# A two-layer hybrid backbone: the attention stage issues its scores in twos

## The chip, the cores and the metric

One Trainium2 chip, 8 cores on two dies. All cores run the same program on their own two context sequences and one latent sequence. The time is that of the slowest core, in microseconds (us) on the device.

## The reference

Two layers; in each the normalised input goes through one projection whose columns feed three mixers: a bidirectional mLSTM, attention and a Fourier mixing. Their gated sum is projected back, and a SwiGLU network follows. The part in which the change lies:

```python
def _attend(q, k, v):          # 8 query heads, 4 key/value heads of 64
    ...
        s = jnp.einsum('bqhgd,bkhd->bhgqk', qi, k, preferred_element_type=jnp.float32) * scale
        p = jax.nn.softmax(s, axis=-1).astype(v.dtype)
        return jnp.einsum('bhgqk,bkhd->bqhgd', p, v)
...
    lf_f = jax.nn.log_sigmoid(lf_f)              # forget gates of the mLSTM
    qk = jax.nn.silu(_short_conv(jnp.concatenate([qm, km], axis=-1), conv_w))
...
    y = jnp.fft.fft2(ug, axes=(1, 3), norm='ortho').real
...
    merged = g_a * (attn @ w_pa) + g_m * (hm @ w_pm) + g_f * (fo @ w_pf)
```

## The kernel before

Each engine has a program of its own; semaphores join them. A layer is: projection of queries, keys and values; the attention stage; the mLSTM core; the merge; the output projection; the SwiGLU network. A core holds 1536 tokens, 512 of context and 1024 latent.

**Attention in units.** `AITEMS` are 16 items (a sweep of queries times a key/value head). The first 8 have one unit each (256 queries, two key chunks of 128), the last 8 have ten units each (512 queries, one key chunk). That makes `NU` = 88 units. For unit u TensorE computes the scores of two heads (`scores(u)`, line 1178). The two heads lie in the two halves of the rows (64 each), so two matmuls run beside each other. They go to banks 0 and 1 for even u, 2 and 3 for odd u. ScalarE takes the exponential of both banks in one instruction, 128x1024, into `PT[u % 4]` (`exps(u)`, line 1599). TensorE then multiplies these with the values, eight matmuls of 65 columns, accumulating in banks 4 and 5 (`values(u)`, line 1192). At an item's end VectorE divides (`finish`, lines 1979 and 1986), and the next item's first values wait for that (`a_nm`).

**Side groups.** Between units TensorE does other matmuls, the side groups, into banks 6 and 7 in turns. `_attention_sides` lays them out once, by costs and expected bank times; the change leaves this table as it is. A full group is two halves of four 512-column matmuls, often in two units. Kinds:

- `ab`, `fe`, `fo`, `fp`: the Fourier mixing (lines 1144, 1152, 1160; outputs ABt, thm, foT)
- `vo`: values and output gate of the mLSTM (line 1124; Vm and, through tanh on line 1688, thv)
- `cv`: the projection for the short convolution (line 1132; cvp, cvs). ScalarE copies it with the middle tap, VectorE adds the two outer taps from the bank (line 2059) and frees the bank; then a silu through tanh (line 1650)
- `gf`, `pf`: Fourier gates and projection (lines 1101, 1116; gfb)
- `at`, `kt`, `tr`: transposes (lines 1073, 1081, 1085; attnT)
- `slab`: a piece of the modulation (line 985; modT)

A group's start waits until the group before it on its bank is copied (`s_free`). ScalarE copies most kinds, VectorE frees `fo`, `pf`, `slab` and `cv`.

**The order on each engine is fixed by u.** TensorE: scores(u+2), values(u), side groups of u; when unit u is the first of an item, its side groups come ahead of its values. ScalarE and VectorE: at step u the exponential of u, then the tasks that `_attention_tasks` put there. A side group that ends in unit u is copied at step u + `LAG` = u + 2. ScalarE also takes the logarithm of the forget gates in three steps behind exponentials 0, 1 and 2 (`act_logf`: absolute value line 1624, exponential 1628, logarithm 1630), and behind exponential 31 (`W_AT`) the exponentials of the decay (`act_decay`, lines 1637 and 1638), which wait for rows that VectorE computes.

ScalarE's functions live in tables; a table load (ACT_TABLE_LOAD) stands ahead of an instruction whose function the loaded table lacks. These loads are put in when the program is compiled.

Of the kernel before, what the change touches and what calls it, by code (L numbers as in the profile page):

```python
# [79 lines left out]
NU = len(UNITS)  # L80
# [27 lines left out]
LAG = 2  # L108
# [134 lines left out]
def the(l, kind, *args):  # L243
    return next(it for it in SIDES if it.l == l and it.kind == kind and it.args == args)
# [6 lines left out]
def _attention_tasks(l):  # L251

    act, dve = {}, {}

    def put(table, u, what):
        table.setdefault(u, []).append(what)

    for u in range(NU):
        for it, half in A_SIDE[l][u]:
            if half == 0:  # L260
                continue
            a = u + LAG
            if it.kind == "slab":
                put(dve, u + 1, ("slab", it))
                continue
            if it.kind in ("fo", "pf"):
                put(dve, u + 1, (it.kind, it))
                continue
            put(act, a, (it.kind, it))
            if it.kind == "vo":  # L270
                put(dve, a + 1, ("vo", it))
            elif it.kind == "cv":
                c, nt = it.args
                put(dve, u + 1, ("cv", it))
                for p in ([0], [], [1, 2])[nt]:
                    put(act, a + 3, ("silu", c, p))
                    put(dve, a + 4, ("silu", c, p))
    return act, dve


# [63 lines left out]
class Kernel:  # L344
# [712 lines left out]
    def pe_side(self, pe, l, it, half):  # L1057

        bank = self.banks[it.bank]
        if half in (0, None) and it.n >= 1:  # L1060
            pe.wait_ge(self.s_free[it.bank], it.n)
        ks = range(8) if half is None else range(4 * half, 4 * half + 4)
        if it.kind == "slab":
            w = ("ada",) + it.args
            self.pe_weight(pe, w)
            self.pe_ada(pe, self.w_view(w, 512), bank[:, 0:8], self.s_full[it.bank])
            return
        if it.kind == "at":
            sw, lt = it.args
            pe.wait_ge(self.a_nm, len(AITEMS) * l + 4 * sw + 4)  # L1070
            tbv = bank[:].bitcast(BF16).rearrange("p (i c) -> p i c", c=128)
            for c in range(4):
                mm = pe.transpose(out=tbv[:, c, :], in_=self.atok[sw % 2][:, lt, c * 128:(c + 1) * 128], identity=self.identb[:])
        elif it.kind == "kt":
            g = it.args[0]
            pe.wait_ge(self.c_km, 12 * (l + 1))
            tbv = bank[:].bitcast(BF16).rearrange("p (i c) -> p i c", c=128)
            for t in range(4):
                for pr in range(2):
                    tok = slice((4 * g + t) * 128, (4 * g + t + 1) * 128)  # L1080
                    mm = pe.transpose(out=tbv[:, 2 * t + pr, :], in_=self.qkmT[:, 2 + pr, tok], identity=self.identb[:])
        elif it.kind == "tr":
            pe.wait_ge(self.g_neg, l + 1)
            for t in range(8) if it.args[0] == 0 else range(8, 12):
                mm = pe.transpose(out=bank[:, (t % 8) * 64:(t % 8) * 64 + 64], in_=self.gf[0:64, t * 128:(t + 1) * 128],
                                  identity=self.identf[0:64, 0:64])
        elif it.kind == "rows":
            nt = it.args[0]
            pe.wait_ge(self.g_w, l + 1)
            for k in ks:  # L1090
                mm = pe.matmul(bank[:], lhsT=self.wgb[:, k, :], rhs=self.hT[:, nt, k, :], start=(k == 0),
                               stop=(k == 7))
        elif it.kind in ("gf", "ga"):
            n, = it.args
            j, nt = PARTS[n]
            w = ("wg", l, it.kind[1], j // 4)
            if n % 12 == 0 and half in (0, None):
                self.pe_weight(pe, w)
            wv = self.w_view(w, 512)
            for k in ks:  # L1100
                mm = pe.matmul(bank[:], lhsT=wv[:, k, (j % 4) * 128:(j % 4 + 1) * 128], rhs=self.hT[:, nt, k, :], start=(k == 0),  # L1101
                               stop=(k == 7))
        elif it.kind in ("pf", "pa"):
            n, = it.args
            j, nt = PARTS[n]
            if it.kind == "pf":
                nk, src, wv = 2, self.foT, self.wpf
                if n == 0:
                    pe.wait_ge(self.d_pf, 16 * (l + 1))
            else:  # L1110
                nk, src = 4, self.attnT
                wv = self.wb[WTAB["wpa", l][0]][:].rearrange("p (k c) -> p k c", c=1024)
                if n == 0:
                    self.pe_weight(pe, ("wpa", l))
            for k in range(nk):
                mm = pe.matmul(bank[:], lhsT=wv[:, k, j * 128:(j + 1) * 128], rhs=src[:, k, nt * 512:(nt + 1) * 512],  # L1116
                               start=(k == 0), stop=(k == nk - 1))
        elif it.kind == "vo":
            t = it.args[0]
            wv = self.w_view(("wvo", l), 512)  # L1120
            if t == 0:
                self.pe_weight(pe, ("wvo", l))
            for k in ks:
                mm = pe.matmul(bank[:], lhsT=self.hc(k, t), rhs=wv[:, k, :], start=(k == 0), stop=(k == 7))  # L1124
        elif it.kind in ("cv", "u"):
            c, nt = it.args
            w = ("wqk" if it.kind == "cv" else "wfu", l)
            wv = self.w_view(w, 512 if it.kind == "cv" else 256)
            if (c, nt) == (0, 0 if it.kind == "cv" else ORD[0]):
                self.pe_weight(pe, w)  # L1130
            for k in ks:
                mm = pe.matmul(bank[:], lhsT=wv[:, k, c * 128:(c + 1) * 128], rhs=self.hT[:, nt, k, :],  # L1132
                               start=(k == 0), stop=(k == 7))
        elif it.kind == "ab":
            t = it.args[0]
            if t == 0:
                pe.wait_ge(self.d_bd, 16)

            tok = slice(t * 128, (t + 1) * 128)
            if t >= 4:  # L1140
                s0 = 512 + 256 * ((t - 4) % 4) + (t - 4) // 4
                tok = slice(s0, s0 + 255, 2)
            for c in range(2):
                mm = pe.matmul(bank[:, c * 256:(c + 1) * 256], lhsT=self.uT[:, c, tok], rhs=self.bd[:, 0:256], start=True, stop=True)
        elif it.kind in ("fe", "fo"):
            c, p = it.args[0], 0 if it.kind == "fe" else 4
            if (it.kind, c) == ("fe", 0) and half in (0, None):
                for cs in range(2):
                    self.pe_weight(pe, ("dft", l, cs))
            for n in ks:  # L1150
                cs, tc = n // 4, p + n % 4
                mm = pe.matmul(bank[:], lhsT=self.ABt[:, 4 + tc, c * 256 + cs * 128:c * 256 + cs * 128 + 128],  # L1152
                               rhs=self.w_view(("dft", l, cs), 512)[:, tc, :], start=(n == 0), stop=(n == 7))
        elif it.kind == "fp":
            seq, c = it.args
            if (seq, c) == (0, 0):
                pe.wait_ge(self.d_dft, 16)
            for n in range(4):
                cs, tc = n // 2, n % 2
                mm = pe.matmul(bank[:, 0:256], lhsT=self.ABt[:, 2 * seq + tc, c * 256 + cs * 128:c * 256 + cs * 128 + 128],  # L1160
                               rhs=self.dft256[:, cs, tc, :], start=(n == 0), stop=(n == 3))
        if half in (1, None):
            mm.then_inc(self.s_full[it.bank], 1)

    def pe_attention(self, pe, l):
        banks = self.banks
# [33 lines left out]
        pe.wait_ge(self.q_qT, 14 * (l + 1))  # L1200
        pe.wait_ge(self.q_on, l + 1)
        pe.wait_ge(self.d_vc, 32 * (l + 1))
        scores(0)
        scores(1)
        for u in range(NU):

            if u + 2 < NU:
                scores(u + 2)
            if UNITS[u][1] == 0:
                for it, half in A_SIDE[l][u]:  # L1210
                    self.pe_side(pe, l, it, half)
            values(u)
            if UNITS[u][1] != 0:
                for it, half in A_SIDE[l][u]:
                    self.pe_side(pe, l, it, half)
        for it in A_TAIL[l]:
            self.pe_side(pe, l, it, None)

# [373 lines left out]
    def act_attention(self, act, l):  # L1592
# [13 lines left out]
        for u in range(max(NU, 1 + max(A_TASKS[l][0]))):  # L1606
            if u < NU:
                exps(u)
            if u < 3:
                self.act_logf(act, l, u)  # L1610
            if u == W_AT:
                self.act_decay(act, l)
            for what in A_TASKS[l][0].get(u, []):
# [805 lines left out]
```

## Time and profile before

| | us |
|---|---|
| median of 3 runs (lowest, highest) | 1818.62 (1817.13, 1932.85) |
| profiled execution, time | 1822.17 |
| profiled execution, span of the slowest core (core 3) | 1820.6 |
| spans of the other cores | 1808.8 to 1818.4 |
| mean granted clock of core 3 | 0.965 |
| attention stage of the first layer | 150 to 384 |
| attention stage of the second layer | 1034 to 1236 |

A granted clock of 1.00 is TensorE at 2.4 GHz, 0.50 at 1.2 GHz. In the rows "bank" stands for any accumulation bank and "wb" for a weight buffer. A number in square brackets at a row's end is the idle time of the engine ahead of the row and what released it. Starts are microseconds from the span's start.

### The profile page before, as it was taken

The page shows a single profiled execution, that of the slowest core. Times are in us where ns is not written, and L with a number is a line of the kernel's source. Part 1 is how long each engine was busy: PE and PEld are TensorE (multiplying, and loading weights), DVE is VectorE, ACT ScalarE, POOL GpSimd, SP SyncE. Part 2 cuts the span into 40 slices and gives each one's busy share as a digit, 9 for nine tenths or more (in the row PEclk, how much of TensorE's full clock was granted, in tenths as well). Part 3 has the DMA queues.
Part 4 walks back from the last instruction along what each step waited for, and adds up shares of the span by engine and source line. Part 5 has one row for each costly group of instructions (what it writes and reads, how often), then busy time and mean ns, then how long its engine had stood idle before and what let it go on. Part 6 is the DMA issues. An engine that isn't in the chain of part 4 may idle for free.

```text
span 1820.6 us, 29621 instructions; the slowest of 8 cores (1808.8 to 1820.6 us)
## 1 busy us (share of the span) xinstructions
PE 1671.0 (92%) x10584; PEld 785.1 (43%) x10584; DVE 692.8 (38%) x1121; ACT 734.5 (40%) x1176; POOL 414.3 (23%) x443
## 2 busy tenths in 40 slices
PE   5687888899899999999998798898999999999999
PEld 4243434344444444444443343344444434444454
DVE  2573742345535221121228465333553531221111
ACT  4557766633426311111335676663342631111111
POOL 1281100036561011111016500003656101100100
PEclk8698999989999999999999999998999999999999
DMA  9936595881566199888171414158146529351812
GB/s 225 139 137 95 66 145 91 142 225 37 62 175 71 22 118 133 104 98 75 47 153 24 69 28 60 47 116 214 43 60 178 67 26 102 49 61 17 94 52 58
DMA packets 196957, 169.59 MB, mean 93 GB/s; under 512 B 57984, under 2 KB 184320, under 8 KB 194256
## 3 DMA queue, kind: packets, MB, share of 16 engines
q0 software_dynamic: 153072, 95.59, 43.2%
q1 hardware_dynamic: 43744, 72.11, 12.7%
q8 instruction: 89, 1.46, 0.3%
q14 instruction: 52, 0.43, 0.1%
HBM read 229.08 MB, written 34.19 MB: 145 GB/s over the span
## 4 chain that ended last, share of the span: by engine, by line
PE 80%; DVE 5%; issue 5%; ACT 5%; POOL 3%; DMA 1%; another core or an unknown queue 0%; DVEq 0%; ACTq 0%; SPq 0%; POOLq 0%
PE bank L1413 25%; PE bank L1441 13%; PE bank L1101 9%; PE bank L1386 4%; PE bank L1355 4%; PE bank L1116 3%; PE bank L1178 3%; PE bank L1192 3%; PE bank L1132 3%; PE bank L1124 3%; PE bank L1347 1%; PE bank L979 1%; DMA xtmp<-xin 1%; PE bank L985 1%; PE bank L1152 1%
## 5 line engine op out<-in xcount | busy, mean ns | idle before, releaser
L1413 PE MATMUL bank<-hT,wb 128*128 128x512 bf16 x2112 | 462.2, 381 | 6.7 <-DVE hid L2278 6.7
L1413 PEld LDWEIGHTS bank<-hT,wb 128*128 128x128 bf16 x2112 | 206.6, 98 | 257.5 <-issue 13.8
L1441 PE MATMUL bank<-hid,f2w 128*128 128x512 bf16 x1056 | 235.4, 379 | 1.0 <-DVE modT L1877 1.0
L2278 DVE TENSOR_TENSOR hid<-bank,fsl 128x512 bf16<-128x512 f32 x132 | 91.1, 692 | 365.7 <-ACT fsl L1817 365.7
L1817 ACT ACTIVATE fsl<-bank 128x512 bf16<-128x512 f32 x132 | 78.7, 598 | 372.8 <-PE bank L1413 371.9
L1599 ACT ACTIVATE PT<-bank 128x1024 bf16<-128x1024 f32 x176 | 180.4, 1025 | 85.2 <-PE bank L1178 84.5
L1101 PE MATMUL bank<-hT,wb 128*128 128x512 bf16 x768 | 191.8, 388 | 19.2 <-DVE gfb L2020 5.5
L1441 PEld LDWEIGHTS bank<-hid,f2w 128*128 128x128 bf16 x1056 | 103.3, 98 | 120.5 <-issue 1.0
L1494 ACT ACTIVATE nsq<-xT 128x512 bf16<-128x512 f32 x96 | 59.3, 629 | 143.1 <-DVE xT L2289 90.7
L1101 PEld LDWEIGHTS bank<-hT,wb 128*128 128x128 bf16 x768 | 70.1, 99 | 101.1 <-issue 30.5
L2289 DVE SCALAR_TENSOR_TENSOR xT<-bank,modT,xT 128x512 f32<-128x512 f32 x48 | 36.0, 751 | 196.5 <-PE bank L1441 196.5
L795 POOL DMA_DIRECT2D wb<-w_f x44 | 38.7, 888 | 312.1 <-PE bank L1413 267.3
L1386 PE MATMUL bank<-merged,wb 128*128 128x512 bf16 x384 | 90.0, 379 | 3.2 <-DVE prm L2257 3.2
L1355 PE MATMUL bank<-hT,wb 128*128 128x512 bf16 x384 | 91.4, 384 | 0.0
L743 POOL DMA_DIRECT2D wb<-w_in x22 | 20.2, 924 | 289.7 <-PE bank L1441 98.0
L1132 PE MATMUL bank<-hT,wb 128*128 128x512 bf16 x288 | 73.6, 388 | 5.4 <-ACT foT L1720 5.4
L1178 PE MATMUL bank<-qT,kT 64*128 64x512 bf16 (+1 forms) x384 | 71.4, 386 | 7.3 <-ACT PT L1599 4.2
L1192 PEld LDWEIGHTS bank<-Vaug,PT 128*128 128x128 bf16 x1408 | 57.5, 100 | 43.8 <-issue 37.1
L1192 PE MATMUL bank<-Vaug,PT 128*128 128x65 bf16 x1408 | 75.5, 198 | 0.3 <-DVE atok L1986 0.3
L933 POOL TENSOR_TENSOR merged<-part,prm 128x512 bf16<-128x512 f32 x48 | 60.7, 1265 | 51.3 <-DVE prm L2257 50.1
L1903 DVE TENSOR_TENSOR ntmp<-xT,nrs 128x512 f32<-128x512 f32 x80 | 62.1, 796 | 19.9 <-ACT nrs L1509 16.6
L911 POOL TENSOR_TENSOR part<-part,gab 128x512 f32<-128x512 f32 x48 | 60.3, 1266 | 28.2 <-DVE gab L2020 28.2
(208 smaller groups left out, 2135.7 us busy)
## 6 DMA issues: line engine op xcount, KB each, us to landing
wb<-w_f POOLq DMA_DIRECT2D x44, 512.0 KB, 9.1
wb<-w_in POOLq DMA_DIRECT2D x20, 1024.0 KB, 13.7
wb<-w_ada POOLq DMA_DIRECT2D x20, 1024.0 KB, 15.3
xs<-xT SPq DMA_DIRECT2D x6, 2048.0 KB, 6.8
fsc<-gfb SPq DMA_DIRECT2D x48, 256.0 KB, 4.4
part<-fsc SPq DMA_DIRECT2D x8, 1536.0 KB, 11.6
xT<-xs SPq DMA_DIRECT2D x6, 2048.0 KB, 17.3
f2w<-w_f POOLq DMA_DIRECT2D x16, 704.0 KB, 16.7
```

The lines of the kernel that those rows point to most:

```text
L1101: mm = pe.matmul(bank[:], lhsT=wv[:, k, (j % 4) * 128:(j % 4 + 1) * 128], rhs=self.hT[:, nt, k, :], start=(k == 0), stop=(k == 7))
L1132: mm = pe.matmul(bank[:], lhsT=wv[:, k, c * 128:(c + 1) * 128], rhs=self.hT[:, nt, k, :], start=(k == 0), stop=(k == 7))
L1178: mm = pe.matmul(banks[2 * (u % 2) + e][:, c * LB:(c + 1) * LB], lhsT=self.kT2[e * 64:e * 64 + 64, g, k0:k0 + 128], rhs=self.qT[e * 64:e * ...
L1192: mm = pe.matmul(banks[4 + e][:, lt * 65:(lt + 1) * 65], lhsT=self.PT[u % 4][:, e, c * LB + lt * 128:c * LB + (lt + 1) * 128], rhs=self.Va ...
L1355: mm = pe.matmul(bank[:], lhsT=gv[:, k, (j % 4) * 128:(j % 4 + 1) * 128], rhs=self.hT[:, nt, k, :], start=(k == 0), stop=(k == 7))
L1386: mm = pe.matmul(banks[g % 6][:], lhsT=wov[:, k, (j % 4) * 128:(j % 4 + 1) * 128], rhs=self.merged[:, PARTS.index((k, nt)), 0, :], start=( ...
L1413: mm = pe.matmul(banks[(2 * i + gv) % 6][:], lhsT=wv[:, k, c0:c0 + 128], rhs=self.hT[:, nt, k, :], start=(k == 0), stop=(k == 7))
L1441: mm = pe.matmul(banks[FBANK[g % 5]][:], lhsT=self.f2w[j][:, k, :], rhs=self.hid[:, k, nt * 512:(nt + 1) * 512], start=(k == 0), stop=(k = ...
L1599: act.activation(out=self.PT[u % 4][:].rearrange("p e x -> p (e x)"), in_=self.pairs[u % 2][:], func=AF.Exp, scale=0.125).then_inc(self.a_ ...
L1817: act.activation(out=self.fsl[i % 2][:], in_=self.banks[(2 * i) % 6][:], func=AF.Silu).then_inc(self.h_sl, 1)
L1903: dve.tensor_tensor(out=self.scaled(ni, o, k)[:], in0=self.xc(k, block_of(ni, o)), in1=self.nrs_of(ni, o)[:], op=ALU.mult).then_inc(self.n ...
L2278: dve.tensor_tensor(out=self.hid[:, j, nt * 512:(nt + 1) * 512], in0=self.banks[(2 * i + 1) % 6][:], in1=self.fsl[i % 2][:], op=ALU.mult). ...
```

## The change

TensorE takes the units in pairs p, p+1 (p even): scores of p+2 and p+3, then values and side groups of p, then those of p+1. The side groups of unit 0 come ahead of everything, behind the first two score groups. Copies of side groups of both units of a pair stand behind the exponential of p+3; the silus move by one step more. The logarithm's three steps are behind exponentials 1, 3 and 5. `pe_channels` adds waits of the Fourier groups for the copies of the `ab` groups that they read.

```diff
@@ _attention_tasks
-            a = u + LAG
+            a = (u | 1) + LAG
...
-                    put(act, a + 3, ("silu", c, p))
-                    put(dve, a + 4, ("silu", c, p))
+                    put(act, a + 4, ("silu", c, p))
+                    put(dve, a + 5, ("silu", c, p))
@@ pe_side
         elif it.kind in ("fe", "fo"):
             c, p = it.args[0], 0 if it.kind == "fe" else 4
+            if c == 0 and half in (0, None):
+                self.pe_channels(pe, l, range(4 + p, 8 + p))
...
             if (seq, c) == (0, 0):
                 pe.wait_ge(self.d_dft, 16)
+                self.pe_channels(pe, l, range(4))
...
+    def pe_channels(self, pe, l, tiles):
+        for t in tiles:
+            ab = the(l, "ab", t)
+            pe.wait_ge(self.s_free[ab.bank], ab.n + 1)
@@ pe_attention
+        def sides(u):
+            for it, half in A_SIDE[l][u]:
+                self.pe_side(pe, l, it, half)
+
         scores(0)
         scores(1)
-        for u in range(NU):
-
-            if u + 2 < NU:
-                scores(u + 2)
-            if UNITS[u][1] == 0:
-                for it, half in A_SIDE[l][u]:
-                    self.pe_side(pe, l, it, half)
-            values(u)
-            if UNITS[u][1] != 0:
-                for it, half in A_SIDE[l][u]:
-                    self.pe_side(pe, l, it, half)
+        sides(0)
+        for p in range(0, NU, 2):
+            if p + 2 < NU:
+                scores(p + 2)
+                scores(p + 3)
+            for u in (p, p + 1):
+                first = UNITS[u][1] == 0
+                if first and u > 0:
+                    sides(u)
+                values(u)
+                if not first:
+                    sides(u)
@@ act_attention
-            if u < 3:
-                self.act_logf(act, l, u)
+            if u in (1, 3, 5):
+                self.act_logf(act, l, u // 2)
```

The order of TensorE at units 32 to 35 of a layer, where one bank is used by two groups of one unit (line 1160 is `fp`, 1132 is `cv`; bank3 in these rows is the pair of banks 6 and 7, bank2 that of 4 and 5, bank0 and bank1 those of the scores). Before:

```order
L1178 MATMUL bank0<-qT_100,kT2_101 128x512 x2
L1192 MATMUL bank2<-Vaug_102,PT0_125 128x65 x8
L1160 MATMUL bank3<-dft256_50,ABt_147 128x256 x4
L1132 MATMUL bank3<-hT_59,wb3_58 128x512 x4
L1178 MATMUL bank1<-qT_100,kT2_101 128x512 x2
L1192 MATMUL bank2<-Vaug_102,PT1_126 128x65 x8
L1132 MATMUL bank3<-hT_59,wb3_58 128x512 x4
```

And now, with the line numbers of the changed kernel (1186 scores, 1200 values, 1163 `fp`):

```order
L1186 MATMUL bank0<-qT_100,kT2_101 128x512 x2
L1186 MATMUL bank1<-qT_100,kT2_101 128x512 x2
L1200 MATMUL bank2<-Vaug_102,PT0_125 128x65 x8
L1163 MATMUL bank3<-dft256_50,ABt_147 128x256 x4
L1132 MATMUL bank3<-hT_59,wb3_58 128x512 x4
L1200 MATMUL bank2<-Vaug_102,PT1_126 128x65 x8
L1132 MATMUL bank3<-hT_59,wb3_58 128x512 x4
```

The second unit's scores moved ahead of the first unit's values and side groups; the rest kept its order.

ScalarE at exponentials 34 to 36, which copies those groups (`fp` to foT, `cv` to cvs, then the silu input thc). Before:

```order
L1599 ACTIVATE PT2_127<-bank0 128x1024
L1720 CAST foT_150<-bank3 128x256
L1599 ACTIVATE PT3_128<-bank1 128x1024
L1699 ACTIVATE cvs_131<-bank3,cwh_54 128x512
L1599 ACTIVATE PT0_125<-bank0 128x1024
L1650 ACTIVATE thc0_142<-cvp_132 128x512
L1720 CAST foT_150<-bank3 128x256
L1599 ACTIVATE PT1_126<-bank1 128x1024
```

And now (1612 is the exponential, 1733 the foT copy, 1712 the cvs copy, 1663 the silu input):

```order
L1612 ACTIVATE PT2_127<-bank0 128x1024
L1612 ACTIVATE PT3_128<-bank1 128x1024
L1733 CAST foT_150<-bank3 128x256
L1712 ACTIVATE cvs_131<-bank3,cwh_54 128x512
L1612 ACTIVATE PT0_125<-bank0 128x1024
L1612 ACTIVATE PT1_126<-bank1 128x1024
L1663 ACTIVATE thc0_142<-cvp_132 128x512
L1733 CAST foT_150<-bank3 128x256
```

The foT copies moved behind the second exponential of their pair.

ScalarE at the start of the stage. Before:

```order
L1599 ACTIVATE PT0_125<-bank0 128x1024
L1624 ACTIVATE t1_140<-gf_105 64x1536
L1599 ACTIVATE PT1_126<-bank1 128x1024
L1628 ACTIVATE t1_140<-t1_140 64x1536
L1599 ACTIVATE PT2_127<-bank0 128x1024
L1630 ACTIVATE t1_140<-t1_140,pv_43 64x1536
L1701 CAST ABt_147<-bank3 128x512
L1599 ACTIVATE PT3_128<-bank1 128x1024
L1684 ACTIVATE Vm_136<-bank3 128x4x64
L1688 ACTIVATE thv0_133<-bank3 128x256
```

And now (1637, 1641 and 1643 are the logarithm's steps, 1714 the ABt copy, 1697 and 1701 Vm and thv):

```order
L1612 ACTIVATE PT0_125<-bank0 128x1024
L1612 ACTIVATE PT1_126<-bank1 128x1024
L1637 ACTIVATE t1_140<-gf_105 64x1536
L1612 ACTIVATE PT2_127<-bank0 128x1024
L1612 ACTIVATE PT3_128<-bank1 128x1024
L1641 ACTIVATE t1_140<-t1_140 64x1536
L1714 CAST ABt_147<-bank3 128x512
L1697 ACTIVATE Vm_136<-bank3 128x4x64
L1701 ACTIVATE thv0_133<-bank3 128x256
L1612 ACTIVATE PT0_125<-bank0 128x1024
L1612 ACTIVATE PT1_126<-bank1 128x1024
L1643 ACTIVATE t1_140<-t1_140,pv_43 64x1536
```

The first tanh (thv0) now stands ahead of the logarithm. The compiled program has 19 table loads where it had 17: in each layer's attention one ahead of the first exponential, one ahead of the logarithm and one ahead of the second tanh (thv1), where there was one ahead of the first exponential and one ahead of thv0.

## Rows read from the trace of the kernel before

**Rows 1.** The page, part 4: the chain that ended last, by engine.
```profile
PE 80%; DVE 5%; issue 5%; ACT 5%; POOL 3%; DMA 1%; another core or an unknown queue 0%; DVEq 0%; ACTq 0%; SPq 0%; POOLq 0%
```
**Rows 2.** Busy time of each engine in the two attention stages, core 3.
```profile
core 3: us, PE busy (x) PEld busy (x) DVE busy (x) ACT busy (x) POOL busy (x), PEclk, DMA share, GB/s
150.00:384.00 234.00, 201.71 (x1841) 94.54 (x1842) 98.97 (x164) 151.13 (x213) 16.67 (x20) 0.92 0.77 121
1034.00:1236.00 202.00, 175.46 (x1443) 78.39 (x1444) 92.42 (x144) 145.30 (x202) 5.32 (x7) 0.97 0.39 71
```
**Rows 3.** Timeline of TensorE, one unit without a wait: start, busy us, instruction.
```profile
1127.49 1.03 PE L1101 MATMUL bank<-hT,wb 128*128 128x512 bf16 x4
1128.35 0.41 PE L1192 MATMUL bank<-Vaug,PT 128*128 128x65 bf16 x8
1128.69 0.39 PE L1178 MATMUL bank<-qT,kT 64*128 64x512 bf16 x2
1129.02 0.42 PE L1192 MATMUL bank<-Vaug,PT 128*128 128x65 bf16 x8
1129.28 1.02 PE L1101 MATMUL bank<-hT,wb 128*128 128x512 bf16 x4
1130.23 0.39 PE L1178 MATMUL bank<-qT,kT 64*128 64x512 bf16 x2
```
**Rows 4.** The chain in order of time, a piece of the SwiGLU network.
```profile
637.34 20.74 PE bank L1413 x96
```
**Rows 5.** Timeline of TensorE, the first two score groups.
```profile
150.53 1.03 PE L1178 MATMUL bank<-qT,kT 64*128 64x256 bf16 x8 [1.53 <-ACT kT L1559]
```
**Rows 6.** Whom TensorE waited for, 1034 to 1237: total, times, longest.
```profile
PE bank L1101 <- DVE gfb L2020: 2.9, 4, 0.9
...
PE bank L1132 <- ACT foT L1720: 2.7, 2, 1.6
PE bank L1160 <- ACT foT L1720: 2.7, 1, 2.7
PE bank L1124 <- ACT thv L1688: 2.5, 1, 2.5
...
PE bank L1178 <- ACT PT L1599: 2.1, 1, 2.1
PE bank L1073 <- ACT attnT L1661: 1.6, 1, 1.6
```
**Rows 7.** Timeline of all engines, units 30 to 34 of the second layer.
```profile
1107.62 0.60 PE L1160 MATMUL bank<-dft,ABt 128*128 128x256 bf16 x4 [2.69 <-ACT foT L1720]
...
1112.12 0.39 PE L1178 MATMUL bank<-qT,kT 64*128 64x512 bf16 x2
...
1113.20 1.61 DVE L2059 SCALAR_TENSOR_TENSOR cvp<-bank,cwh,cvp 128x510 f32<-128x510 f32 x2 [6.27 <-ACT cvp L1699]
...
1117.76 1.02 ACT L1599 ACTIVATE PT<-bank 128x1024 bf16<-128x1024 f32 x1
...
1119.18 0.37 ACT L1720 CAST foT<-bank 128x256 bf16<-128x256 f32 x1
...
1119.70 1.02 PE L1132 MATMUL bank<-hT,wb 128*128 128x512 bf16 x4 [1.63 <-ACT foT L1720]
```
**Rows 8.** Timeline of ScalarE, two exponentials that stand together.
```profile
1161.41 1.96 ACT L1599 ACTIVATE PT<-bank 128x1024 bf16<-128x1024 f32 x2
```
**Rows 9.** Timeline of all engines at the start of the first attention stage.
```profile
153.56 1.48 ACT L1624 ACTIVATE t<-gf 64x1536 f32<-64x1536 f32 x1
...
161.37 1.28 ACT L1688 ACT_TABLE_LOAD   x1
162.66 0.39 ACT L1688 ACTIVATE thv<-bank 128x256 f32<-128x256 f32 x1
...
168.11 1.02 PE L1124 MATMUL bank<-wb,hT 128*128 128x512 bf16 x4
```
**Rows 10.** Busy time behind two of the waits; the granted clock is behind POOL's count.
```profile
1109.00:1111.00 2.00, 2.00 (x14) 0.81 (x13) 0.00 (x0) 0.76 (x1) 0.00 (x0) 0.50 1.23 200
1120.00:1123.00 3.00, 3.00 (x30) 1.23 (x29) 1.41 (x1) 1.56 (x2) 0.70 (x1) 1.00 0.10 16
```

## The prediction

> **What bounds the kernel now.** The chain that ended last comes first: 80% of it is TensorE, 5% each VectorE, ScalarE and issue [rows 1], and its long pieces are matmuls. The change touches only the attention stage, run once per layer: 150 to 384 us and 1034 to 1236 us. There TensorE is busy 201.7 of 234 and 175.5 of 202 us, ScalarE 151 and 145 us [rows 2]. So the stage goes at TensorE's pace except where TensorE waits, and the two questions are what one turn of the loop costs there and which waits it has.
>
> The timeline of TensorE over one unit without a wait answers the first [rows 3]. From the first of two score matmuls to the first values matmul 0.33 us pass (1128.69 to 1129.02), from the values to the side group 0.26 us (1129.28), and four side matmuls take until the next scores 0.95 us (1130.23). In a long run without any switch 96 matmuls of 512 columns take 20.74 us [rows 4], 0.216 us each. The two score matmuls use one half of the rows each and run beside each other, so they need 0.216 us; 0.33 leaves 0.11 us lost behind them. Four side matmuls need 0.864 us; 0.95 leaves 0.09 us lost ahead of the scores. **A score group costs about 0.19 us beside its own work.** Values behind side matmuls lose nothing (1127.49 to 1128.35 is 0.86 us for four). Four pairs of 256-column score matmuls stand together at the stage's start and take 1.03 us in all at half clock [rows 5], where 256 columns at 1.2 GHz take 0.213 us a pair: between pairs of the same kind nothing is lost.
>
> The waits of TensorE answer the second [rows 6]. The long ones in a layer are for copies that ScalarE makes out of banks 6 and 7: foT 2.7 and up to 1.6 us, thv 2.5, attnT 1.6; then 2.9 us in four waits for VectorE's gfb, and 2.1 us for PT, the exponential. ScalarE is no bound in sum, but its place in the queue is what these waits are made of.
>
> **The change part by part.**
>
> *Scores of two units together.* Of 88 score groups a layer the first two already stand together; the other 86 become 43 double ones. 43 × 0.19 = 8.2 us a layer, **16.3 us in both**, all on TensorE. This is also the most the reordering can give.
>
> *The copies behind every second exponential.* A side group that ends in an even unit was copied behind exponential u+2, and now behind u+3. Two exponentials in a row take 1.96 us, one 1.02 [rows 8], so the copy comes 0.94 us later. This costs nothing where TensorE needs the bank only in a later pair. It costs where the same bank is used again within the pair of units. The wait in the trace that shows it: an exponential at 1117.76, then the silu input, the foT copy at 1119.18, and TensorE starts at 1119.70 after 1.63 us of waiting [rows 7]. With a second exponential in between it would start near 1120.6 and wait 2.57 us. By the table of side groups there are seven such places in a layer: units 6, 8, 18 and 24 to 25, 32, 34, 52. At each, all TensorE work ahead of the place is counted (score pair 0.53, values 0.25, half group 0.86, 256-column group 0.22 us) against 0.55 us to the first exponential, 1.86 for both, 0.6 for the copy and 0.14 to TensorE. The added waits come to between 0.6 and 1.0, on average 0.75: **+5.2 us a layer**. Bounds: nothing where the cover is better than counted, 7 × 0.94 = 6.6 us.
>
> *The convolution's groups.* Their bank is freed by VectorE, which takes two taps (1.61 us, [rows 7]) after ScalarE's copy. That copy is now behind a second exponential, in two pairs behind silus too. At units 40, 44 and 72 the next user of that bank comes within the cover that is lost. Ready 2.35, 1.85 and 1.5 us into the pair against an arrival at 0.78, where 0.5, 0 and 0 us of waiting stand today: about 1.0 each, **+3.3 us a layer** (0 to 5).
>
> *Less between two groups.* Until now a score group (0.41 us with its losses) stood between the two units of a pair and hid part of a wait for VectorE (gfb, foT, atok). Now both stand ahead. Pairs 10, 12, 22, 76, 80 and 84 each give 0.1 to 0.6 back, and the values of unit 5 and 7 wait some 0.26 us for the division of the unit before: **+2.3 us a layer** (0 to 4). VectorE's queue goes the other way at pairs 68 and 78 or 66, where silus or a finished division no longer stand ahead of what TensorE waits for: −1.7 us; a dozen small reliefs (pairs 14, 16, 48 to 62) −1.1 us.
>
> *The three steps of the logarithm.* They move from behind exponentials 0, 1, 2 to behind 1, 3, 5. Good: exponential 1 no longer waits for a 1.48 us step. Bad: tanh of the first output gate (line 1688) now comes before the logarithm. Today tables are loaded once ahead of exponential 0 and once ahead of that tanh, 1.28 us [rows 9]. The built program of the changed kernel has three loads there in each layer, one ahead of the logarithm and one ahead of the next tanh, so **one more, 1.28 us**. Walked through from exponential 0 at 152.5: exponentials 1, 2, 3 end near 157.7, the first copies near 160.2, exponentials 4 and 5 at 162, load and logarithm 164.8, the copy, the load and tanh 167.2 us. TensorE then starts the next output group at about 167.3 where it did at 168.11 [rows 9], and the pair at unit 6 ends some 0.8 us earlier, three pairs' 0.19 included: −0.3 us beyond them. The bounds are −1 and +3 us a layer. ScalarE: Activation LUTs of the Trainium skill (Table sets) says to batch calls by set, which speaks against this move, and (What ACT_TABLE_LOAD costs) that a switch is about 2.66 us with its drain. In this trace tanh starts 1.29 us after the load (161.37 to 162.66), so the measured 1.28 stands; by the page the two layers would lose 2.8 us more.
>
> *The decay at exponential 31* waits for VectorE's rows today, and the foT copy behind it holds TensorE 2.69 us. That point is set by VectorE's chain, so 0.38 us won just ahead of it is lost there, with 0.1 us for moving the output gate's product behind: +0.3 us a layer after what the later pair regains. *The new waits of pe_channels*, 12 a layer, wait for copies made long before: nothing, at most 12 × 0.1 us if the sequencer doesn't run ahead.
>
> **The sum.** Added a layer: 5.2 + 3.3 + 2.3 − 1.7 − 1.1 − 0.3 + 0.3 = 8.0 us. Both layers: 16.0 us lost against 16.3 us won, so nothing is left before the clock. The granted clock is the last term. Behind the wait of 2.69 us that ends at 1107.62 it is 0.50, 1.2 GHz; behind the one of 1.63 us it is 1.00, 2.4 GHz [rows 10]. From 1107.62 to the scores at 1112.12 [rows 7] TensorE takes 4.5 us for a 256-column group of 0.43, two half groups of 0.86, a score group of 0.41 and values of 0.25, which with 0.1 of switching are 2.9 us at the full clock: one such fall costs 1.6 us. The wait of 2.57 us foreseen at unit 34 is of that kind, in both layers: +3.2; one of today's (layer 0, unit 66, 2.6 us for modT) shrinks to some 1.5: −1.6. Together **+1.6 us**. The profiled execution took 1822.17 us, 1.6 more than its span of 1820.6, 3.6 above the median of 1818.62 shown; 1818.6 + 1.6 gives **1820 us**.
>
> **The rivals.** (1) *The gain stays.* If the copies are hidden better than counted, because TensorE's cover ahead of a reused bank is longer or ScalarE starts its exponentials sooner, half of the 16.0 us goes and with it the fall of the clock: 1818.6 − 16.3 + 8.0 − 1.6, about 1809; with no added wait at all 1802. For it: half of the pairs today have no wait beyond 0.03 us. Against it: the seven places already wait 1 to 1.6 us, so they have no cover at all. Chance 0.25. (2) *The clock decides; slower than before.* Waits of 2.0 to 2.4 us foreseen at units 6, 18, 32 and 52 lie between the 1.6 that left the clock alone and the 2.5 and more that brought it down. If 2.0 is enough, eight more falls of 1.6 us in the two layers: 12.8 us, 1833. TensorE: Matmul & The Clock Gate of the Trainium skill (HAM oscillation) tells of just this, idle gaps between bursts that send the array back to half rate. Chance 0.24. (3) *The start goes wrong*: load and logarithm stand in front of copies that TensorE needs, +3 us a layer: 1826. It is inside my forecast's own range of 1812 to 1828, whose chance is 0.48. (4) The order isn't what it says: excluded by the rows of the order, 0.03 left for all else.
>
> **How the numbers follow.** The likeliest time is 1820. The range takes in most of both rivals: 1804 to 1834 us. A measurement of this kernel tells no change from about 2%, 36 us; the whole gain is 16.3 us, so faster by over 2% has 0.01, slower 0.02, within 2% 0.97.
>
> **What the changed profile would show.** Two score groups with about 0.22 us between their starts and 43 fewer returns a layer; exponentials in twos of 1.96 us; the wait ahead of line 1132 for foT 2.5 us at unit 34 and for attnT 2.4 at unit 52; three table loads at the start of a layer's attention; in sum the attention stages as long as before within 8 us, with more waiting and less issue. I am wrong if the copy waits don't grow by 0.75 each, or if the clock falls in many more stretches than today's.

## The result, and the profile after

The changed kernel takes 1834.76 us (median of 4, 1829.95 to 1838.12), the kernel before on the same chip 1818.40. The ratio is 1.0083 [1.0069, 1.0097]: 15 us slower, where 1820 was the likeliest and 1833 the time of the rival on the clock. The profiled execution took 1829.95 us with a span of 1828.2 (core 1). Where a median and its ratio disagree below, some executions were disturbed, and the ratio leaves these out.

The chain by engine, to be held against [rows 1]: TensorE has lost 4 points; VectorE, ScalarE, issue and DMA have gained one each.

```profile
PE 76%; ACT 6%; DVE 6%; issue 6%; POOL 3%; DMA 2%; another core or an unknown queue 0%; SPq 0%; DVEq 0%; ACTq 0%; POOLq 0%
```

Busy time of each engine in the two attention stages of core 1; the granted clock stands behind POOL's count (compare [rows 2]).

```profile
151.00:379.00 228.00, 188.63 (x1772) 89.37 (x1770) 94.72 (x157) 143.02 (x205) 15.10 (x17) 0.91 0.66 110
1036.00:1246.00 210.00, 174.94 (x1441) 79.43 (x1442) 92.02 (x144) 142.72 (x204) 5.47 (x7) 0.93 0.37 69
```

In the second stage TensorE is busy as long as before (174.9 against 175.5 us) although 43 score switches are gone, and the clock is 0.93 where it was 0.97. The waits of TensorE in the same stage, 1036 to 1247 (compare [rows 6]):

```profile
PE bank L1132 <- ACT foT L1733: 4.1, 2, 2.3
PE bank L1124 <- ACT attnT L1674: 3.9, 2, 2.0
...
PE bank L1163 <- ACT foT L1733: 3.0, 1, 3.0
PE bank L1154 <- ACT ABt L1714: 2.6, 1, 2.6
PE bank L1116 <- DVE cvs L2072: 2.4, 5, 1.0
PE bank L1073 <- ACT attnT L1674: 2.3, 1, 2.3
...
PE bank L1124 <- ACT thv L1701: 1.8, 2, 1.6
...
PE bank L1101 <- DVE cvp L2072: 1.3, 1, 1.3
PE bank L1186 <- ACT PT L1612: 1.1, 3, 0.5
```

The same view of the kernel before, second stage of core 3, has these rows beside those of [rows 6]:

```profile
PE bank L1124 <- ACT attnT L1661: 2.2, 2, 1.1
...
PE bank L1152 <- ACT ABt L1701: 1.3, 1, 1.3
...
PE bank L1101 <- DVE cvp L2059: 0.4, 1, 0.4
...
PE bank L1116 <- DVE cvs L2059: 0.3, 1, 0.3
```

Summed over all rows of this view, TensorE waited 27.2 us before and 35.6 now; in the first stage 28.6 and 39.8. The loss isn't in the waits alone, as the next table shows. It is a mean over the eight cores of one profiled execution each. A stage is taken from its first score matmul to its last values matmul; "half clock" is how much of it had a granted clock of 0.50.

| us | stage 1 | half clock | stage 2 | half clock | time against before |
|---|---|---|---|---|---|
| before | 217.1 | 23.4 | 201.6 | 12.0 | |
| changed | 224.1 | 31.6 | 209.8 | 26.2 | 1.0083 [1.0069, 1.0097] |
| e1_copies_even | 213.9 | 27.1 | 197.3 | 13.0 | 0.9953 [0.9937, 0.9968] |
| e2_log_first | 225.8 | 39.4 | 209.7 | 30.4 | 1.0107 [1.0085, 1.0129] |
| e3_both | 213.2 | 30.3 | 197.0 | 16.9 | 0.9950 [0.9934, 0.9966] |
| e4_near | 213.1 | 28.3 | 196.1 | 16.7 | 0.9968 [0.9956, 0.9981] |
| e5_five_early | 214.7 | 22.6 | 199.5 | 13.9 | 0.9958 [0.9914, 1.0003] |
| e6_five_late | 221.6 | 32.9 | 207.2 | 25.0 | 1.0039 [0.9999, 1.0079] |
| e7_split | 216.3 | 24.4 | 201.6 | 15.1 | 0.9994 [0.9943, 1.0045] |
| e8_before_waits | 217.5 | 22.5 | 203.0 | 14.7 | 0.9973 [0.9934, 1.0012] |
| e9_decay33 | 210.4 | 21.4 | 195.9 | 11.3 | none, see below |
| e10_decay37 | 209.8 | 20.0 | 195.9 | 12.2 | 0.9938 [0.9920, 0.9956] |

The two stages grew by 7.0 and 8.2 us, and 22.4 us more of them ran at 1.2 GHz. The three stretches outside them were 1 to 3 us shorter each in this execution, 5.6 in sum, so the mean span of a core grew by 9.6 us only. Now the waits behind which the clock fell. TensorE's timeline in the second stage of core 1, idle time in brackets:

```profile
1053.28 1.64 PE L1124 MATMUL bank<-wb,hT 128*128 128x512 bf16 x4 [1.58 <-ACT thv L1701]
...
1060.36 1.87 PE L1124 MATMUL bank<-wb,hT 128*128 128x512 bf16 x4 [1.96 <-ACT attnT L1674]
1067.43 1.02 PE L1124 MATMUL bank<-wb,hT 128*128 128x512 bf16 x4 [1.96 <-ACT attnT L1674]
...
1087.68 1.86 PE L1154 MATMUL bank<-wb,ABt 128*128 128x512 bf16 x4 [2.58 <-ACT ABt L1714]
...
1122.14 1.02 PE L1132 MATMUL bank<-hT,wb 128*128 128x512 bf16 x4 [1.80 <-ACT foT L1733]
...
1127.91 1.19 PE L1132 MATMUL bank<-hT,wb 128*128 128x512 bf16 x4 [2.33 <-ACT foT L1733]
...
1169.42 0.46 PE L1073 MATMUL bank<-identb,atok 128*128 128x128 bf16 x4 [2.34 <-ACT attnT L1674]
```

And two microseconds behind each of these waits, as windows; the clock is again behind POOL's count:

```profile
1054.00:1056.00 2.00, 2.00 (x13) 0.89 (x12) 0.43 (x2) 1.44 (x3) 0.00 (x0) 0.50 1.24 207
1061.00:1063.00 2.00, 2.00 (x13) 1.01 (x12) 0.18 (x1) 0.00 (x0) 0.00 (x0) 0.50 0.00 0
1068.00:1070.00 2.00, 2.00 (x27) 1.12 (x26) 1.81 (x4) 0.10 (x1) 0.00 (x0) 1.00 0.00 0
1088.00:1090.00 2.00, 2.00 (x16) 1.10 (x15) 1.83 (x3) 0.00 (x0) 0.00 (x0) 0.50 0.00 0
...
1123.00:1125.00 2.00, 2.00 (x26) 0.92 (x25) 1.29 (x2) 0.53 (x1) 0.00 (x0) 1.00 1.23 206
1129.00:1131.00 2.00, 2.00 (x13) 0.80 (x11) 0.00 (x0) 0.00 (x0) 0.70 (x1) 0.50 0.16 10
1170.00:1172.00 2.00, 2.00 (x6) 0.73 (x5) 0.00 (x0) 0.56 (x1) 0.00 (x0) 0.50 0.00 0
```

The first row is the start of the stage; then come the places foreseen, units 6, 8, 18, 32, 34 and 52. Behind 2.58, 2.33 and 2.34 us the clock is 0.50; behind 1.80 it is 1.00; 1.96 us shows both. And behind the 1.58 us at the start it is 0.50, though it was 1.00 behind 1.63 us in [rows 10]. In the first stage of the same core the clock fell at units 18, 34 and 52 too (2.68, 2.27 and 2.34 us), and at 32, behind 1.75 us:

```profile
237.68 1.82 PE L1132 MATMUL bank<-hT,wb 128*128 128x512 bf16 x4 [1.75 <-ACT foT L1733]
```

The window behind it:

```profile
238.00:240.00 2.00, 2.00 (x13) 1.05 (x12) 1.84 (x2) 0.00 (x0) 0.00 (x0) 0.50 1.17 161
```

A wait behind which the clock falls is paid twice, once as idle time and once in the matmuls behind it: four 512-column matmuls that show as 1.02 us at the full clock (1122.14) show as 1.87 at 1060.36. That is what TensorE: Matmul & The Clock Gate of the Trainium skill (HAM oscillation) describes, idle gaps between bursts of work that bring the array back to half rate. The trace of core 1 agrees for the waits of 2.27 us and more. Other cores show longer waits behind which nothing fell. These two are from core 2, the first of the kernel before, the second of the changed one:

```profile
1109.34 0.60 PE L1160 MATMUL bank<-dft,ABt 128*128 128x256 bf16 x4 [2.68 <-ACT foT L1720]
1118.49 0.60 PE L1163 MATMUL bank<-dft,ABt 128*128 128x256 bf16 x4 [3.02 <-ACT foT L1733]
```

The windows behind them:

```profile
1110.00:1112.00 2.00, 2.00 (x18) 0.84 (x16) 0.00 (x0) 1.12 (x3) 0.00 (x0) 1.00 1.02 125
1119.00:1121.00 2.00, 2.00 (x19) 0.86 (x18) 0.00 (x0) 1.45 (x3) 0.00 (x0) 1.00 1.12 147
```

So a long wait makes a fall more frequent, not certain. Units 6, 18, 32, 34 and 52 of both layers are ten places on each core. In the changed kernel the clock fell behind 8 of them on cores 1 and 2 and behind 4 to 7 on the others, 5.75 on average; in the kernel before behind 0.4.

### The profile page after: what moved, and what is told of

It is laid out like the page before. It is cut to its first block, busy times and chain, and to the rows that moved or that the text cites. A ratio compares the mean times of both kernels' runs of the same rounds, so it can differ in the third digit from the quotient of the medians.

```text
span 1828.2 us, 29647 instructions; the slowest of 8 cores (1820.4 to 1828.2 us)
## 1 busy us (share of the span) xinstructions
PE 1662.2 (91%) x10584; PEld 784.6 (43%) x10584; DVE 691.6 (38%) x1121; ACT 727.6 (40%) x1178; POOL 414.2 (23%) x443
## 3 DMA queue, kind: packets, MB, share of 16 engines
q1 hardware_dynamic: 43744, 72.11, 12.2%
## 4 chain that ended last, share of the span: by engine, by line
PE 76%; ACT 6%; DVE 6%; issue 6%; POOL 3%; DMA 2%; another core or an unknown queue 0%; SPq 0%; DVEq 0%; ACTq 0%; POOLq 0%
PE bank L1426 25%; PE bank L1454 12%; PE bank L1101 8%; PE bank L1368 4%; PE bank L1399 4%; PE bank L1116 3%; PE bank L1132 2%; PE bank L1124 2%; PE bank L1186 2%; PE bank L1200 2%; ACT PT L1612 2%; DMA wb<-w_ada 1%; PE bank L1360 1%; PE bank L979 1%; DMA xtmp<-xin 1%
## 5 line engine op out<-in xcount | busy, mean ns | idle before, releaser
L1101 PE MATMUL bank<-hT,wb 128*128 128x512 bf16 x768 | 192.9, 389 | 18.8 <-DVE gab L2033 5.0
L1612 ACT ACTIVATE PT<-bank 128x1024 bf16<-128x1024 f32 x176 | 170.8, 1027 | 38.6 <-PE bank L1186 38.6
L1200 PEld LDWEIGHTS bank<-Vaug,PT 128*128 128x128 bf16 x1408 | 63.6, 102 | 57.4 <-issue 40.0
L743 POOL DMA_DIRECT2D wb<-w_in x22 | 20.4, 936 | 297.8 <-PE bank L1454 97.9
L1124 PE MATMUL bank<-wb,hT 128*128 128x512 bf16 x192 | 59.1, 438 | 10.7 <-ACT attnT L1674 5.9
## 6 DMA issues: line engine op xcount, KB each, us to landing
wb<-w_in POOLq DMA_DIRECT2D x20, 1024.0 KB, 12.8
part<-fsc SPq DMA_DIRECT2D x8, 1536.0 KB, 11.8
```

What stands on the lines that cost most here:

```text
L1200: mm = pe.matmul(banks[4 + e][:, lt * 65:(lt + 1) * 65], lhsT=self.PT[u % 4][:, e, c * LB + lt * 128:c * LB + (lt + 1) * 128], rhs=self.Va ...
L1612: act.activation(out=self.PT[u % 4][:].rearrange("p e x -> p (e x)"), in_=self.pairs[u % 2][:], func=AF.Exp, scale=0.125).then_inc(self.a_ ...
```

## The experiments

Ten kernels. All but e8 start from the changed kernel.

**e1_copies_even**: the copies of even units behind their own unit's exponential again.

```diff
-            a = (u | 1) + LAG
+            a = u + LAG
...
-                    put(act, a + 4, ("silu", c, p))
-                    put(dve, a + 5, ("silu", c, p))
+                    put(act, a + 3, ("silu", c, p))
+                    put(dve, a + 4, ("silu", c, p))
```

> The changed kernel, but copies of side groups stand again behind exponential u+2 and the silus one step earlier; TensorE's order, the logarithm's place and the 19 table loads stay as changed. Theory A (the copies' delay makes TensorE wait 2 us and more inside a pair, and the granted clock falls behind such waits): both attention stages lose most of what they gained in length, about 5 to 8 us a layer, and the stretches at 0.50 in the second stage go from 26 us back to about 13; the kernel takes 1816 to 1822 us. Theory B (the cost lies in the logarithm's three steps and their extra table load): at most 2 us a layer change, 1831 to 1835 us. Theory C (the scores in twos themselves are the cost, by the cover that they take from VectorE's waits): within 2 us of the changed kernel too.

1810.64 us, ratio 0.9953: 24 us below the changed kernel and 8 below the one before. So the copies carry the loss, and more of it than their waits alone: the two stages are 22.7 us shorter than in the changed kernel, while TensorE's waits in them, summed and averaged over the cores, fell by 16.1 us.

**e2_log_first**: the changed kernel with the logarithm at its old place.

```diff
-            if u in (1, 3, 5):
-                self.act_logf(act, l, u // 2)
+            if u < 3:
+                self.act_logf(act, l, u)
```

> The changed kernel, but the logarithm's three steps stand behind exponentials 0, 1 and 2 as before, which takes the table loads back from 19 to 17. Theory A: only the first eight units change, 1 to 2 us a layer, 1831 to 1833 us. Theory B: 5 us or more a layer, 1825 us or less. All of the pairs behind unit 8 keep their spans under either.

1839.58 us, ratio 1.0107: not faster, rather 4 us slower, though the intervals overlap. The compiled program is back at 17 table loads and nothing is won by that. **e3_both** makes both edits.

> The changed kernel with both undone: copies behind exponential u+2 and the logarithm behind exponentials 0, 1 and 2. What is left of the change is TensorE's order and the waits for the ab copies. If the switch price of 0.19 us holds, 86 fewer switches give 16 us less the cover that VectorE's waits lose, 2 to 4 us a layer: 1806 to 1812 us, faster than the kernel before. If the scores in twos are the cost (theory C), 1820 us or more.

1812.07 us, ratio 0.9950, the same as e1 within the intervals. So the logarithm's place and the third load, which move together in these runs, have no price together that the ratios show, and the theory that they make the loss has fallen.

**e4_near** has the logarithm first and copies behind the first exponential only those groups whose bank is used again in the same pair of units; the silus stay where the change put them.

```diff
+                near.add(last[it.bank][0])
...
-            a = (u | 1) + LAG
+            a = (u if it in near else u | 1) + LAG
```

> As the previous one with the logarithm first, but only those side groups whose bank is used again within the same two units are copied behind exponential u+2; all others stay behind the second exponential. Theory A: the waits of 2 us and more are gone as in the run before, and fewer exponentials are held up by a copy: 1804 to 1812 us. If the copies' delay matters outside these places too (the convolution's groups, freed by VectorE), it stays 2 to 4 us above the run before.

1813.35 us, ratio 0.9968. Most of the loss sits in groups whose bank is wanted again at once. That the other copies stay late costs 3 us by the ratios of e4 and e3, or nothing: the intervals overlap, and e4's two stages are 1.0 us shorter than e3's.

**e5_five_early** narrows this to five places of a layer, ten in both, which are the units 6, 18, 32, 34 and 52 of the prediction.

```diff
+FIVE = {("at", (0, 0)), ("ab", (10,)), ("fp", (1, 0)), ("fp", (1, 1)), ("at", (2, 0)), ("at", (2, 1))}
...
-            a = (u | 1) + LAG
+            a = (u if (it.kind, it.args) in FIVE else u | 1) + LAG
```

> The changed kernel with six side groups copied behind the first exponential of their pair again: the groups whose bank is wanted again within the pair at units 6, 18, 32, 34 and 52 of a layer. Everything else stays behind every second exponential. Theory A (a handful of places in each layer make waits of 2.0 to 2.4 us, and the granted clock falls behind them): these ten places carry most of the 24 us that lie between the changed kernel and the version with all copies early, so the time falls to 1812 to 1819 us, and the second attention stage is at half clock for clearly less time than the 26 us of the changed kernel. Theory B (the loss is spread over all copies, above all those of the convolution's groups, whose bank VectorE frees): the five places bring back only their waits, 10 x 0.94 us, and the time is 1824 to 1829 us.

The ratio is 0.9958 [0.9914, 1.0003], 1.25% or 23 us below the changed kernel's; the profiled execution took 1813.59 us. TensorE's waits in the second stage of core 1:

```profile
PE bank L1166 <- ACT foT L1736: 3.0, 1, 3.0
PE bank L1127 <- ACT attnT L1677: 3.0, 2, 2.0
...
PE bank L1135 <- ACT foT L1736: 1.8, 2, 0.9
...
PE bank L1157 <- ACT ABt L1717: 1.7, 1, 1.7
PE bank L1076 <- ACT attnT L1677: 1.4, 1, 1.4
```

The convolution's groups (now line 1135) wait 1.8 us for foT instead of 4.1, the other three rows 0.9 less each: 5.0 us a layer, 10.0 in both. Half clock fell from 57.8 us in both stages to 36.5, by 21.3. A microsecond of it can cost 0.5 us at most, where nothing but matmuls runs. In the changed kernel's first stage core 5 needed 220.0 us with 20.5 of them at half clock and core 1 228.1 with 40.9, and their waits are equal within 0.1 us: 8.1 us for 20.4, or 0.40 each. Between the two, at 0.45, an estimate, the 21.3 us are worth 9.6 (8.5 to 10.7). With the 10.0 of waits, if the first layer is like the second (all waits of both stages, averaged over the cores, fell by 11.0), that makes 19.6; the stages became shorter by 9.4 + 10.3 = 19.7 us. **The waits and the clock carry about half each.** This is a sum and no experiment: no run changes the clock without the waits. At the ten places the clock fell 0.5 times a core where it was 5.75. The clock at units 32, 34 and 52 in e5, behind waits of 0.89, 0.89 and 1.42 us:

```profile
1113.00:1115.00 2.00, 2.00 (x26) 0.92 (x25) 1.90 (x2) 0.60 (x2) 0.00 (x0) 1.00 1.24 207
1120.00:1122.00 2.00, 1.77 (x16) 0.90 (x15) 1.63 (x4) 1.86 (x3) 0.29 (x1) 1.00 0.42 39
1156.00:1158.00 2.00, 2.00 (x20) 1.05 (x18) 1.06 (x2) 1.51 (x2) 0.00 (x0) 1.00 0.00 0
```

**e6_five_late** is the reverse: e1 with the copies of these groups (and of the gate group 7 behind them) late.

```diff
-            a = u + LAG
+            a = (u | 1 if (it.kind, it.args) in FIVE else u) + LAG
```

> The opposite of the run before: all copies early as in the version with early copies (1810.6 us), and only these six groups (and the Fourier gate group behind them in the same queue, so that the banks stay in order) behind the second exponential of their pair. Theory A: 1821 to 1834 us, most of the way back to the changed kernel, with waits of 2.0 to 2.5 us ahead of the Fourier and convolution groups at these units and more half clock. Theory B: the ten waits alone, 1813 to 1820 us.

1829.35 us, ratio 1.0039, 16 us above e1's ratio, with 25.0 us at half clock in the second stage against 13.0. Its waits in the second stage of core 4 are those of the changed kernel again:

```profile
PE bank L1135 <- ACT foT L1736: 4.3, 2, 2.5
PE bank L1127 <- ACT attnT L1677: 3.9, 2, 2.8
...
PE bank L1157 <- ACT ABt L1717: 3.1, 1, 3.1
...
PE bank L1076 <- ACT attnT L1677: 2.3, 1, 2.3
```

These places alone bring back 0.86% of the 1.30% between e1 and the changed kernel, and in e5 undoing them alone takes away 1.25%.

**e7_split** asks for the price of a score group by itself: e1 with the second scores back behind the first values in 31 pairs of a layer.

```diff
-                scores(p + 3)
+                if UNITS[p][1] == 0:
+                    scores(p + 3)
...
+                if u == p and not first and p + 2 < NU:
+                    scores(p + 3)
```

> The version with early copies, with the scores of p+3 put back behind the values of p in the 31 pairs of a layer whose first unit isn't an item's first. It undoes the grouping of the scores there and nothing else: 62 more score groups that stand alone in the two layers. If one such group costs the 0.19 us that was read from the trace of the kernel before, the time is 1810.6 + 11.8, about 1822 us, less what the score group gives back as cover for waits (2 to 4 us): 1818 to 1823. If the switch is hidden behind waits anyway, it stays at 1809 to 1813.

Ratio 0.9994, 0.41% or 7.5 us above e1's, with an interval of 0.5% on either side, so the ratio alone doesn't part the two; the stages are 2.4 + 4.3 = 6.7 us longer. Of the 11.8 us for 62 groups some 7 are seen. Another 3.0 came back as cover: TensorE's waits in the two stages, averaged over the cores, are that much shorter than in e1. The piece of TensorE's timeline where the groups stand alone shows the whole price:

```profile
1227.72 0.42 PE L1200 MATMUL bank<-Vaug,PT 128*128 128x65 bf16 x8
1228.07 0.39 PE L1186 MATMUL bank<-qT,kT 64*128 64x512 bf16 x2
1228.39 0.62 PE L1081 MATMUL bank<-identb,qkmT 128*128 128x128 bf16 x8
```

From 1227.72 to 1228.39 are 0.67 us; the values take 0.25 (0.26 in [rows 3]) and the scores 0.22, which leaves 0.20. In the changed kernel a double group runs like this:

```profile
1221.39 1.03 PE L1101 MATMUL bank<-hT,wb 128*128 128x512 bf16 x4
1222.35 0.61 PE L1186 MATMUL bank<-qT,kT 64*128 64x512 bf16 x4
1222.88 0.42 PE L1200 MATMUL bank<-Vaug,PT 128*128 128x65 bf16 x8
```

1221.39 to 1222.88 is 1.49 us for 0.864 + 0.432 of work, again 0.2 lost, once for two units.

**e8_before_waits** is the kernel before with the calls of `pe_channels` and nothing else.

> The kernel before with nothing but the added waits of the Fourier groups for the copies that they read (24 waits in two layers). All theories: no change, at most 2.4 us more. Should it be slower than that, the added waits and not the order carry part of the loss.

1819.37 us against 1820.01, ratio 0.9973 [0.9934, 1.0012]: no cost that shows.

**e9_decay33** and **e10_decay37** look for a better version: e1 with the decay's exponentials behind exponential 33, and behind 37. In e1 TensorE still waits 2.68 us for foT, whose copy stands behind the decay, and on the slowest core the clock fell there. The edit of e10 beside that of e1 (e9 has 33):

```diff
-W_AT = 31
+W_AT = 37
```

> The version with early copies, and the decay's exponentials behind exponential 33 where they stand behind 31. In the version with early copies a copy of foT stands behind the decay, which waits for VectorE's rows; TensorE waits 2.7 us for it in each layer and runs at half clock behind it. If the waits of over 2 us and the clock behind them are what is lost (theory A), two such places go: 2 x (1.2 to 2.2 us of waiting, 1.6 us of clock), 1803 to 1807 us. If the 2.8 us of the decay on ScalarE then hold the exponentials or the copies of the next pair (rival), the wait only moves: 1808 to 1813 us.

> The same with the decay behind exponential 37, where no Fourier group is near. Theory A: 1802 to 1807 us; rival (the wait moves to another place, or the memory stage waits for the decay): 1808 to 1813 us.

e9's profiled execution took 1806.66 us; it has no ratio, so it stays inconclusive. e10 took 1808.62 us, ratio 0.9938 [0.9920, 0.9956]. Its wait ahead of the convolution's group behind the Fourier ones, core 2:

```profile
1097.90 1.02 PE L1132 MATMUL bank<-hT,wb 128*128 128x512 bf16 x4 [0.77 <-DVE foT L2041]
```

The wait for the copy behind the decay is gone and one of 0.77 us for VectorE is left. The stages are 4.1 + 1.4 us shorter than in e1, but the ratio is only 0.15% lower, 2.7 us, and the intervals overlap: e10 is the fastest version measured, and that it beats e1 isn't shown. Both are about half a per cent faster than the kernel before, and neither interval reaches 1.

## Where the prediction was right and where it was wrong

The time lies in the range, but the likeliest course, 1820 us, didn't come; most of the rival on the clock did.

*The switch: right.* 0.19 us was foreseen, 0.20 is seen in two places. The 16.3 us of the reordering is that price times 86; no run measures it whole, and e7 showed 6.7 us and 3.0 of cover for 62 groups priced at 11.8.

*The waits: right in kind, 3.6 us short.* At units 6, 8, 18, 32, 34 and 52 of the second layer the changed kernel waits 1.96, 1.96, 2.58, 1.80, 2.33 and 2.34 us. Before it was 1.08, 1.08, 1.28, 1.1, 1.63 and 1.64: 0.7 to 1.3 more each, 0.86 on average against 0.75; at the seventh place, units 24 to 25, there is one of 0.73 where none stood. The convolution's taps in that layer (2.4 + 1.3 us now for cvs and cvp, 0.3 + 0.4 before) cost 3.0 a layer against 3.3. All waits together grew by 8.4 and 11.2 us between the two slowest cores, 19.6 in both layers against the 16.0 that I had summed (18.8 as a mean over the cores). Unit 34 was to wait 2.57 and waited 2.33 us (2.27 in the first layer).

*The clock: the step that failed.* I took only unit 34's wait for one that brings the clock down, +3.2 with one fall less elsewhere, +1.6 us, because today's waits of 1.6 left it alone and those of 2.5 did not; between these I chose the upper end. Both ends were read from one core: on core 2 of the same execution the clock stayed at 1.00 behind 2.68 us. So they couldn't sort the waits, and those between needed a share of falls. The runs show 22.4 us more at half clock, and at 0.45 that is 10.1 us (9.0 to 11.2): 8.5 above the term. Of the ten places at units 6, 18, 32, 34 and 52 of the two layers I had two at half clock; there were 5.75 on average, and eight on core 1, all but unit 6 of the first and unit 32 of the second layer. Rival 2 had all ten, at 12.8 us beyond my term. So its mechanism decided, at two thirds of its price.

*The start: wrong in sign, small.* Up to unit 6 I had 0.85 us less a layer. From the first scores to those of unit 8 it is 20.9 us in both layers where it was 20.3 and 20.4 (1036.40 to 1057.25, and 1034.24 to 1054.67 before): 0.5 more. The first two pairs gained 3.4 us in the second layer and the third gave back 3.8, 7.25 us where it took 3.46. The row at 1053.28 above is in that third pair: TensorE waits 1.58 us for thv there and goes on at half clock, and a wait of 0.66 us for ABt stands ahead of it. In the kernel before the wait for thv, 2.50 us, stood one pair earlier, ahead of 1046.91. Averaged over cores and layers the stretch is 20.6 us in the changed kernel, 20.8 in e1 and 20.4 in the kernel before; with the logarithm at its old place it is 20.3 in e2 and in e3. So its new place and the load together cost 0.3 to 0.5 us a layer, too little to show in the ratios. ScalarE at the start, first layer of core 1, shows the loads as foreseen:

```profile
160.58 1.28 ACT L1643 ACT_TABLE_LOAD   x1
161.87 1.58 ACT L1643 ACTIVATE t<-t,pv 64x1536 f32<-64x1536 f32 x1
...
164.20 1.28 ACT L1701 ACT_TABLE_LOAD   x1
165.50 0.39 ACT L1701 ACTIVATE thv<-bank 128x256 f32<-128x256 f32 x1
```

Each switch takes 1.29 to 1.30 us from the load's start to the function's. ScalarE: Activation LUTs of the Trainium skill (What ACT_TABLE_LOAD costs) puts a switch at about 2.66 us, load and drain; the load agrees, the drain isn't seen here, and the measurement decides.

*The sum.* −16.3 for the switches, +19.6 for the waits and +10.1 for the clock make +13.4; the two stages measure 15.2 us longer, and the ratio says 15. That these two agree is in part luck, as the profiled execution is the fastest of the four. 1.8 us stay without a name; a clock price of 0.50 would explain 1.1 of them. *The rival "the gain stays"* is wrong for the changed kernel, but e1 shows what it priced: without late copies 8 us of the 16.3 are kept. Where the other 8 go in e1 wasn't tried one by one. Its table row has 4.7 us more at half clock than the kernel before, and its trace shows six waits for the exponential (3.2 us in the second stage, where the kernel before had one of 2.1). One of them, 0.81 us ahead of 1151.56, comes behind an early copy that waited 1.21 us for its group and so held both exponentials.

## What to carry to other kernels

A wait of TensorE is to be priced together with what the clock does behind it: where a change lengthens waits into the gap between those that this kernel's trace shows harmless and those behind which the clock falls, every such place can be paid twice, so the forecast should hold about half of these falls and not none; and the gap is to be read from all cores, not one. And work put behind another instruction on a helper engine costs most where its buffer is wanted again within that delay: here five such places a layer turned a gain of half a per cent into a loss of nearly one, and e5 and e6 showed it by moving the copies of these alone.

## What the hardware showed unexpectedly

Two waits of the same length, 1.96 us, for a copy to the same tile, seven microseconds apart, had different clocks behind them (0.50 at 1061, 1.00 at 1068), and a wait of 1.75 us had 0.50 where one of 1.80 at the same unit of the other layer had 1.00. On core 2 even 3.02 us left it at 1.00. So the length of a wait alone doesn't tell, and cores that run the same program differ by it, by up to 8.1 us in one stage.
